# Projection and filler matmuls split from their evictions, the recurrence split from its group norm, y in a pool bank, block-diagonal state transitions

### What does this kernel compute?

```python
h = rmsnorm(x, g_pre[l]) * (1.0 + scale[:, None]) + shift[:, None]
proj = h @ w_in[l]
u_a, z_a, shifted, gate_a, gate_b = jnp.split(proj, split_in, axis=-1)
...
kk = kk / jnp.maximum(jnp.linalg.norm(kk, axis=-1, keepdims=True), 1e-12)
...
# wkv7, per token:
sa = jnp.einsum('bhvk,bhk->bhv', state, a_t)
state = (state * w_t[:, :, None, :] + sa[..., None] * b_t[:, :, None, :]
         + v_t[..., None] * k_t[:, :, None, :])
y = jnp.einsum('bhvk,bhk->bhv', state, r_t)
...
mu_o = jnp.mean(o, axis=-1, keepdims=True)
var_o = jnp.mean(jnp.square(o - mu_o), axis=-1, keepdims=True)
o = ((o - mu_o) * lax.rsqrt(var_o + LNX_EPS)).reshape(bsz, s, RWKV_WIDTH)
...
merged = (jax.nn.sigmoid(gate_a) * (y_a @ w_br_a[l])
          + jax.nn.sigmoid(gate_b) * (y_b @ w_br_b[l]))
out = merged @ w_out[l]
```

### What does the change do?

- `sP` becomes `sP1` (matmuls) and `sP2` (evictions), `sD` becomes `sD1` and `sD2`, `sE` becomes `sE1` and `sE2`, `sB_` becomes `sB1` (recurrence and y) and `sB2` (group norm). Marks let matmuls run at most two groups ahead of their evictions.
- `pBY` joins the pool as its fourth bank; y is summed in a bank taken after the recurrence of the step.
- The 64x64 transitions of two heads become one block-diagonal 128x128 matmul per chunk.
- The per-head factors are no longer spread to 512 columns in SBUF; a stride-0 weight spreads them in 16 matmuls of 64 output rows, in place of 8 of 128.
- The group norm subtracts the mean by accumulating into y's own bank; the two low-rank products of layer 0 are padded with zeros to 128 rows.
- Some copies move between VectorE and ScalarE; small sums and the conditioning products use columns of `pBU`.
- `v_tok`, `mRB`, `mRK` and `ZA` are doubled; `mP`, `Wi`, `zq` and one `yo` share other buffers.

```diff
-    POOLB = [("pb%d" % i, pb[i]) for i in range(3)]
+    POOLB = [("pb%d" % i, pb[i]) for i in range(3)] + [("pbY", BY)]
...
         def bcast_split(v, hl, vk, hk_):
-            o = hl.rearrange("p q (e j) -> p q e j", j=64)
-            vb3 = v.unsqueeze(2).to_broadcast([128, 8, 64])
-            k.act(o[:, 0, :, :], vb3, AF.Copy, [vk], [hk_])
-            k.tt(o[:, 1, :, :], vb3, o[:, 0, :, :], ALU.subtract, [vk, hk_], [hk_])
+            k.cp(hl[:, 0, :], v, [vk], [hk_])
+            k.tt(hl[:, 1, :], v, hl[:, 0, :], ALU.subtract, [vk, hk_], [hk_])
+
+        def bcast_mm(outf, hl, hk_, w):
+            for b in range(4):
+                for h in range(2):
+                    hs_ = slice(h * 64, h * 64 + 64)
+                    for q in range(2):
+                        j = 2 * b + h
+                        k.mm(outf(hs_, b), hl[:, q, j:j + 1].to_broadcast([128, 64]), ident, q == 0, q == 1, [hk_, "ident"], w)
...
+                        if gi >= 2:
+                            P.ctl("need", "Pe%d" % (gi - 2))
...
+                if l == 0:
+                    k.mm(H.v(W), lw[:, ps_], tw[:, ts_], True, True, ["lw", "lwz", "tw"], [H])
...
-                k.act(Wi, S_, AF.Exp, ["S"], ["Wi"], scale=C0)
+                k.act(S_, S_, AF.Exp, ["S"], ["S"], scale=C0)
...
-                k.ts2(kmod, tha, dc(l, DKA2 + p), dc(l, DOKA + p), ALU.mult, ALU.add, ["tha", dk], ["kmod"], fast=0.5)
+                k.act(kmod, tha, AF.Identity, ["tha", dk], ["kmod"], bias=dc(l, DOKA + p), scale=dc(l, DKA2 + p))
...
-                k.cp(ZA[:, :, 1, :], Fu[:, :, 64:128], FKEYS, ["ZAa"], eng="dve")
+                k.cp(ZA[:, :, 1, :], Fu[:, :, 64:128], FKEYS, [zak], eng="act")
...
-                k.cp(d_["DT"].rearrange("p (b a) x -> p a b x", a=2), Fp[:, :, :, 64:128], FKEYS, ["DT" + sk], eng="act")
+                for h in range(2):
+                    k.cp(DT4[hds(h), :, :, h * 64:(h + 1) * 64], Fp[hds(h), :, :, 64:128], FKEYS, ["DT" + sk], eng="act")
...
                 for c in range(8):
-                    for h in range(2):
-                        k.mm(BU[hds(h), 0:64], DT[hds(h), c, :], Hall[hds(h), c, :], True, True,
-                             ["DT" + sk, "Ha%d" % c + sk], ["pbU"])
+                    k.mm(BU[:, 0:64], DT[:, c, :], Hall[:, c, :], True, True, ["DT" + sk, "Ha%d" % c + sk], ["pbU"])
...
-                    k.cp(f_y, BY, ["pbY"], ["f_y"], eng="act")
-                    P.ctl("mark", "By%d" % si)
-                    k.cp(bxB, f_y, ["f_y"], ["bxB"], fast=0.5)
-                    k.mm(BU[:, 0:W], bdm, bxB, True, True, ["bdm", "bxB"], ["pbU"])
-                    k.tt(f_y, f_y, BU, ALU.subtract, ["f_y", "pbU"], ["f_y"])
-                    k.act(bxB, f_y, AF.Square, ["f_y"], ["bxB"])
+                    k.cp(bxB, Hy.v(W), [Hy], ["bxB"], eng="act")
+                    k.mm(Hy.v(W), bdm, bxB, False, True, ["bdm", "bxB"], [Hy], skip=True)
+                    k.act(bxB, Hy.v(W), AF.Square, [Hy], ["bxB"])
+                    k.cp(f_y, Hy.v(W), [Hy], ["f_y"], eng="act")
+                    P.ctl("free", Hy)
...
-                    H = Hold()
-                    P.ctl("alloc", H)
                     for j in range(16):
-                        k.mm(H.v(1, lambda a, j=j: a[:, j:j + 1]), dA[:, j * 128:(j + 1) * 128], condT[:, kt:kt + 1], True, True,
-                             ["dA", "condT"], [H])
+                        k.mm(BU[:, 96 + j:97 + j], dA[:, j * 128:(j + 1) * 128], condT[:, kt:kt + 1], True, True,
+                             ["dA", "condT"], ["pbU"])
...
-            lists = streams(*(f for i_, f in enumerate((sB_, sF, sE, sP, sA_, sD)) if ONLY is None or i_ in ONLY))
+            lists = streams(*(f for i_, f in enumerate((sB1,sF,sB2,sE1,sE2,sP2,sP1,sA_,sD2,sD1)) if ONLY is None or i_ in ONLY))
```

More of the change, by code:

```diff
@@ L403, in _cd, with mm @@
         return 0.165 + n / 960.0 * mult
-    def mm(self, out, lhsT, rhs, start, stop, r, w, mult=1.0):
-        self.P.op("pe", lambda e: e.matmul(rv(out), lhsT, rhs, start=start, stop=stop), r, w,
+    def mm(self, out, lhsT, rhs, start, stop, r, w, skip=False):
+        self.P.op("pe", lambda e: e.matmul(rv(out), lhsT, rhs, start=start, stop=stop, skip_group_check=skip), r, w,
                   cost=max(64.0, self._n(out)) / 2400.0 * (0.5 if lhsT.shape[0] <= 64 and lhsT.shape[1] <= 64 else 1.0),
@@ L567, in build_program @@
             k.cp(m[hs, :], mtmp[hs, hs], ["mtmp"], [mk_])
-    for (t_, v_, kk) in ((bd1, 1.0, "bd1"), (bdm, 1.0 / 64, "bdm")):
+    for (t_, v_, kk) in ((bd1, 1.0, "bd1"), (bdm, -1.0 / 64, "bdm")):
         k.memset(t_, 0.0, [kk])
@@ L712, in main_phase @@
         T = {}
+        T["lw2"] = A.take([128, 1024], BF16) if l == 0 else None
         def g_scan():
@@ L721, in g_scan @@
                 d_["z2"] = A.take([128, W], F32)
-                d_["DT"] = A.take([128, 8, 64], BF16)
+                d_["DT"] = A.take([128, 8, 128], BF16)
                 d_["OW"] = A.take([128, 8, 64], F32)
@@ L727, in g_scan @@
                 T[nm] = A.take([128, W], BF16)
-            for nm in ("kt_tok", "bt_tok", "v_tok"):
+            T["v_tok"] = [A.take([128, 4, 128], BF16) for _ in range(2)]
+            for nm in ("kt_tok", "bt_tok"):
                 T[nm] = A.take([128, 4, 128], BF16)
-            for nm in ("mRB", "mRK", "mP", "mAK"):
-                T[nm] = A.take([128, 8, 64], BF16)
-            for nm in ("XA", "ZA", "NP0", "NP1"):
+            for nm in ("mRB", "mRK"):
+                T[nm] = [A.take([128, 8, 64], BF16) for _ in range(2)]
+            T["mAK"] = A.take([128, 8, 64], BF16)
+            T["ZA"] = [A.take([128, 8, 128], BF16).rearrange("p u (a t) -> p u a t", a=2) for _ in range(2)]
+            for nm in ("XA", "NP0", "NP1"):
                 T[nm] = A.take([128, 8, 128], BF16).rearrange("p u (a t) -> p u a t", a=2)
@@ L736, in g_scan @@
             T["bxB"] = A.take([128, W], BF16)
-            T["yo"] = [A.take([128, W], BF16) for _ in range(2)]
+            T["yo"] = [A.take([128, W], BF16)]
             T["Hn"] = A.take([128, 64], F32)
@@ L893, in sP, with sP2 @@
                             load_pw(wi + NPW)
+                        P.ctl("mark", "Pm%s%d" % (nm, si))
+                    elif tb == 3 and wi + NPW < len(seq):
+                        load_pw(wi + NPW)
+        def sP2():
+            gi = 0
+            P.ctl("need", "prel")
+            for si in range(NSI):
+                p, tb = divmod(si, 4)
+                s_ = si % 2
+                full = isfull(tb)
+                for ni, nm in enumerate(names):
+                    if tb == 0:
+                        k.memset(cy[:, ni:ni + 1], 0.0, ["cy_" + nm])
+                    if ni < 2 or full:
+                        P.ctl("need", "Pm%s%d" % (nm, si))
+                        H = phs.setdefault((si, nm), Hold())
                         if si > 0:
@@ L906, in sP, with sE1, v3 @@
                     P.ctl("mark", "P%s%d" % (nm, si))
-        def sE():
+        def sE1():
+            for si in range(NSI):
+                p, tb = divmod(si, 4)
+                s_ = si % 2
+                full = isfull(tb)
+                d_ = ST[s_]
+                ts_ = slice(tb * W, (tb + 1) * W)
+                ps_ = slice(p * 128, (p + 1) * 128)
+                sk = "@%d" % s_
+                ar, Wt, bon, z2 = d_["ar"], d_["Wt"], d_["bon"], d_["z2"]
+                at = ar[:, 0, :].rearrange("p (c t) -> p c t", t=64)
+                rt = ar[:, 1, :].rearrange("p (c t) -> p c t", t=64)
+                Wv = Wt[:, :, 1:65]
+                def v3(x):
+                    return x.rearrange("p (c t) -> p c t", t=64)
+                if p == 0:
+                    P.ctl("need", "pre3")
+                H = Hold()
+                P.ctl("alloc", H)
+                if l == 0:
+                    k.mm(H.v(W), lw[:, ps_], tw[:, ts_], True, True, ["lw", "lwz", "tw"], [H])
+                else:
+                    k.mm(H.v(W), lw[0:64, ps_], tw[0:64, ts_], True, True, ["lw", "tw"], [H])
+                k.act(sg, H.v(W), AF.Tanh, [H, dk], ["sg"], bias=dc(l, DHW + p), scale=0.5)
+                P.ctl("free", H)
+                H = Hold()
+                P.ctl("alloc", H)
+                if l == 0:
+                    k.mm(H.v(W), T["lw2"][:, ps_], tw[:, ts_], True, True, ["lw2", "lw2z", "tw"], [H])
+                else:
+                    k.mm(H.v(W), lw[64:128, ps_], tw[64:128, ts_], True, True, ["lw", "tw"], [H])
+                k.act(tha, H.v(W), AF.Tanh, [H, dk], ["tha"], bias=dc(l, DHA + p), scale=0.5)
+                P.ctl("free", H)
+                k.ts2(sg, sg, 0.5, 0.5, ALU.mult, ALU.add, ["sg"], ["sg"], fast=0.5)
+                k.scan(S_, smask, sg, ["smask", "sg"], ["S"])
+                if si >= 2:
+                    P.ctl("need", "Bc%d" % (si - 2))
+                k.act(Wv, v3(S_), AF.Exp, ["S"], ["Wt" + sk], scale=-C0)
+                if si < 2:
+                    k.memset(Wt[:, :, 0:1], 1.0, ["Wt" + sk])
```

(155 more changed lines are left out.)

213 lines of the change are left out of this document (62 added, 151 removed).

### Where does the old version spend its time?

How to read it: one execution, slowest core, us unless ns; L and a number is a source line. 1 busy time by engine, 2 the same in 40 slices (tenths; PEclk the granted TensorE clock), 3 DMA queues, 4 the chain that set the end, 5 groups by cost and what they waited for, 6 DMA issues and landing times.

```text
span 4337.9 us, 105964 instructions; the slowest of 8 cores (4312.6 to 4337.9 us)
## 1 busy us (share of the span) xinstructions
PE 3672.8 (85%) x40212; PEld 1823.4 (42%) x40212; DVE 2619.1 (60%) x6047; ACT 1731.1 (40%) x3476; POOL 595.7 (14%) x833
## 2 busy tenths in 40 slices
PE   1159989889999999998799888799999999886788
PEld 1124444444444444443344333344444444442333
DVE  2246676666776667324455466577777777784445
ACT  1245455445545555421100133456655555551001
POOL 1111110101111010121000100122022112102110
PEclk9999999999999999999899899899999999997899
DMA  8743552635345231563355733354244424317483
GB/s 167 144 64 57 75 79 49 75 56 79 63 67 76 42 48 30 85 87 45 63 137 116 142 117 117 53 65 56 38 60 59 50 42 59 41 23 98 101 158 146
DMA packets 496118, 339.37 MB, mean 78 GB/s; under 512 B 357472, under 2 KB 466304, under 8 KB 487168
## 3 DMA queue, kind: packets, MB, share of 16 engines
q0 software_dynamic: 394512, 170.84, 34.1%
q1 hardware_dynamic: 101104, 161.74, 12.2%
HBM read 431.96 MB, written 71.32 MB: 116 GB/s over the span
## 4 chain that ended last, share of the span: by engine, by line
PE 68%; DVE 13%; issue 6%; DMA 6%; ACT 5%; DVEq 1%; POOL 1%; SPq 1%; ACTq 0%; POOLq 0%
PE pb L406 48%; PE pF L406 10%; ACT big L420 5%; DVE big L424 5%; PE pFC L406 4%; DVE big L436 4%; DMA big<-w_ada 3%; PE pBU L406 3%; PE pFC L411 1%; PE pBY L406 1%; DVE big L428 1%; DMA big<-w_out 1%; DMA big<-w_br_b 1%; DVEq L290 1%; DVE big L432 1%
## 5 line engine op out<-in xcount | busy, mean ns | idle before, releaser
L406 PE MATMUL pb<-big 128*128 128x512 bf16 (+2 forms) x10656 | 2592.7, 382 | 165.4 <-ACT big L420 32.8
L406 PEld LDWEIGHTS pb<-big 128*128 128x128 bf16 (+2 forms) x10656 | 941.3, 99 | 1234.0 <-issue 352.0
L420 ACT ACTIVATE big<-big 128x64 bf16<-128x64 f32 (+5 forms) x1160 | 560.0, 494 | 771.5 <-DVE big L436 436.9
L141 POOL DMA_DIRECT2D big<-w_in x648 | 483.9, 773 | 2380.4 <-PE pb L406 920.9
L406 PE MATMUL pF<-big 64*64 64x128 bf16 (+2 forms) x15080 | 621.2, 221 | 73.9 <-DVE big L424 44.0
L424 DVE TENSOR_TENSOR big<-big 128x512 bf16<-128x512 f32 (+8 forms) x800 | 464.8, 582 | 214.1 <-ACT big L420 159.8
L406 PEld LDWEIGHTS pF<-big 64*64 64x64 bf16 (+1 forms) x15080 | 394.2, 110 | 399.4 <-issue 281.9
L420 ACT ACTIVATE big<-pb 128x512 f32<-128x512 f32 (+1 forms) x456 | 219.7, 484 | 842.2 <-PE pb L406 796.2
L420 ACT ACTIVATE big<-pFC 128x512 bf16<-128x512 f32 (+1 forms) x655 | 388.9, 594 | 316.5 <-PE pFC L406 254.8
L424 DVE TENSOR_TENSOR big<-pF,big 128x512 bf16<-128x512 f32 (+1 forms) x495 | 341.0, 689 | 258.9 <-ACT big L420 149.5
L436 DVE SCALAR_TENSOR_TENSOR big<-big 128x64 f32<-128x64 f32 (+4 forms) x1216 | 396.6, 330 | 87.6 <-ACT big L420 12.5
(11 more groups left out here) (116 smaller groups left out, 1986.1 us busy)
## 6 DMA issues: line engine op xcount, KB each, us to landing
big<-w_in POOLq DMA_DIRECT2D x648, 128.0 KB, 4.3
big<-w_ada POOLq DMA_DIRECT2D x96, 512.0 KB, 8.0
big<-x SPq DMA_DIRECT2D x32, 1024.0 KB, 8.9
sgT<-big SPq DMA_DIRECT2D x192, 128.0 KB, 2.1
big<-sgT SPq DMA_DIRECT2D x192, 128.0 KB, 3.5
big<-w_out POOLq DMA_DIRECT2D x32, 512.0 KB, 18.3
xmid<-big SPq DMA_DIRECT2D x16, 1024.0 KB, 5.9
yabT<-big SPq DMA_DIRECT2D x96, 128.0 KB, 1.8
```

Of the source, the lines that this page charges most:

```text
L141: return e.dma_start(out=out, in_=in_)
L406: self.P.op("pe", lambda e: e.matmul(rv(out), lhsT, rhs, start=start, stop=stop), r, w, cost=max(64.0, self._n(out)) / 2400.0 * (0.5 if lh ...
L420: return e.activation(out=rv(out), in_=rv(in_), func=func, scale=scale, **kw)
```

### How fast was the old version?

| | before |
|---|---|
| median of 3 runs | 4340.43 us (4340.36 to 4344.63) |
| the profiled execution, its own time | 4339.45 us |
| its span, slowest core | 4337.9 us |
| PE busy | 3672.8 us, 85% |
| VectorE busy | 2619.1 us, 60% |
| ScalarE busy | 1731.1 us, 40% |
| GpSimd busy | 595.7 us, 14% |
| chain that ended last: PE, VectorE, issue, DMA, ScalarE | 68%, 13%, 6%, 6%, 5% |

### What was predicted before the run?

The prediction took TensorE to bound both main phases. From 4340 us it took 45 us of TensorE matmul time and 30 us of idle, giving 4265 us, 8 times in 10 between 4165 and 4340.

### Faster or slower?

The edit saved 4.2% of the run time.

The changed kernel takes 4157 to 4158 us: 0.9579 of the kernel before, 95% interval 0.9556 to 0.9602, so about 182 us less.

A forecast was written before the change was run, and what follows sets the result against it.

The forecast's parts named there:

- the side: Whole kernel: faster by over 0.2% at chance 0.75, within 0.2% at 0.07, slower at 0.18.
- The place: Both main phases: TensorE sets the time, busy 397 of 434 us in one stretch and 402 of 433 in another.
- the idle given back: TensorE waits in the two phases: about a tenth of some 300 us of idle regained, 30 us.
- The array term: TensorE's matmul time: cheaper transitions, dearer broadcasts and layer 0 padding, net about 45 us less.
- The broadcasts: 112 broadcasts: eight more matmuls each at up to 0.058 us add about 52 us, changes of shape about 12 more.
- The transitions: 512 chunks: a pair costs about 0.26 us, one block-diagonal matmul at most 0.058; saves about 100 us.
- Neither is the limit: VectorE loses about 3.5 us a step, ScalarE gains about 1.2; neither engine was held to limit the kernel.
- The feared slower end: Half-height broadcasts cost 0.1 us each, conditioning and small sums in the recurrence's bank stall TensorE, no idle regained: about 4390 us.

The follow-up runs named there:

- four pieces put back on VectorE: Changed kernel with kmod's scale-and-shift, half of ZA's copy, and group norm's y cast and mean subtraction back on VectorE: 4092.2 and 4098.0 us, ratio 0.9427.
- six streams: Changed kernel, ten streams fused to six (recurrence with group norm, elementwise halves, projections and fillers with evictions): 4266.6 us; also without fourth pool bank: 4234.4 us.

### Why was the prediction right about the side and wrong about the size?

**The main cause.** More than half of the gain comes from filler matmuls that may be placed before the evictions of the group ahead of them. With projections and fillers fused with their evictions again and all else kept, the changed kernel took 4251.6 us, 94 of the 182 us back; with matmuls and evictions still apart but one group at a time it took 4297.1 us, 140 back; with the fillers alone allowed a second group it took about 4128 us, less than the change itself. The scheduler fixes the order ahead of time, so a stall in PE's queue is filled only if a wide matmul free of that wait stands there. The waits show it: fused, the state updates of the recurrence waited 82 us for ScalarE in the two phases of core 0, in the changed kernel 32.

**The place was right.** The prediction said that TensorE sets the time in both main phases. On core 0 the phases lost 181 us, all of the change in span: 81 of PE's idle and 100 of its busy time. About 45 of the 100 are not less work but less time at the 1.2 GHz clock.

**The step that failed: the idle given back.** The prediction took 300 us of idle, said rightly that the order decides the waits ahead of scan matmuls, and gave back "about a tenth, 30 us", a share that it took from no measured wait. It measured 81, of which the split of projections and fillers gave 72. Such a wait costs TensorE nothing if other matmuls stand ahead of it, so the right measure was how many wide matmuls the order could move into the waits. They wait less now: the idle ahead of the scan's 64x64 products into `pF` fell from 20.6 to 10.2 us between 434 and 1736 us.

**A term that the sum did not have: the clock.** The prediction counted busy time as work. On core 0, PE was busy at 1.2 GHz for 221 us of the two phases before, and for 132 after; wide matmuls start 0.427 us apart there and 0.216 at 2.4 GHz (medians of the traces), so about 45 us came back in this way. With projections and fillers fused it was 189 us, so most of this came with the idle. Why the clock follows the idle no run here separates.

**The array term was about right, by parts that were not.** Forecast was 45 us less work on TensorE. PE's busy time fell by 100, and by 74 with projections and fillers fused; with half of the time at 1.2 GHz taken off, either is 55 to 58 us less. The broadcasts were priced at the full start-to-start time of a 128-column matmul, 64 us in all. Measured, 16 half-height ones take 0.57 us to the next start and about 0.11 to enter, against 0.46 for the eight of before: 112 times 0.22 is 25 us. They run at 0.036 us each, less than the 0.054 us that a quarter of a wide matmul's 0.217 makes, so pairs overlap. The Trainium skill, page "TensorEngine Tiling (Array Packing)", section "Key Properties", says that different tiles run in parallel and that changing the tiling mode drains TensorE; the trace agrees as far as it shows them: the overlap just named, and 0.11 us for going to another shape.

**The transitions were priced rightly one by one, and not in sum.** Pair against block-diagonal was forecast at 0.26 to 0.058 us for all 512 chunks, 100 us. One now holds the array for 0.03, but not every pair had cost that much. Of the 512 in the kernel before (core 0), 255 stood between two wide matmuls, without idle and at 2.4 GHz; 53 stood between other 64x64 products, where a pair takes 0.02 us to the next start, and some 110 more had such products on one side, which need the change of shape anyway. With the pairs put back PE's busy time rose by 37 us (about 57 with the clock taken off as above), and yet the kernel took 4154.8 us, the same: PE's idle fell by 49, with 39 us less on ScalarE and 31 us less waiting for it. The saving and the second copy of the transitions about cancel.

**"Neither is the limit" was too simple for ScalarE.** VectorE lost 186 us in the two phases and ScalarE gained 62. With four pieces put back on VectorE the kernel ran in 4092 and 4098 us, ratio to the kernel before 0.9427 (0.9364 to 0.949) against 0.9579 (0.9556 to 0.9602) for the change. So the moves cost the change some 60 us, though ScalarE was busy for only 53% of the phases and VectorE for 63%. Waits of TensorE for ScalarE, whose copies the next matmul of the scan needs, are 23 of the 45 us of idle that this run gave back. Another 20 are waits for DMA, and that these come from the pieces moved is not shown.

**The feared slower end did not come.** Its price of 0.1 us for a half-height broadcast matmul measured 0.036. It also held that conditioning products in the recurrence's bank would stall TensorE. They do wait 20.3 us for weights in PE's queue between 434 and 1736 us (core 7), but not for the bank: with four pieces back on VectorE, or with the fillers alone two ahead, the same products in the same bank do not wait for weights at all.

**What stays open:** some 20 us of the work saved, for 55 are more than 57 for the transitions less 25 for the broadcasts. By the same estimate layer 0 lost 38 us of work and layer 1 17, and the padded low-rank products are in layer 0, but they were not run alone. Open too are differences of some 30 us, which a new order alone can make: with six streams, dropping the fourth bank made the kernel 32 us faster, 4266.6 to 4234.4.

### What carries over to other kernels?

Where a scheduler fixes the order and TensorE has waits, give it independent matmuls before saving columns: a second filler group in flight, kept apart from its eviction, was worth more than any cheaper shape here. Count the banks first, since every group in flight holds one: with the fillers two ahead, three banks cost 45 us against four, and the same split put alone into the kernel before, with three banks, cost 840 us, for which the banks are the likely but untested reason. Split busy time by the granted clock before calling it work. And an engine's share of busy time does not say whether work may be moved to it; ask which engine's copies the next matmul waits for.

### What was not expected of the hardware?

- A 64-column matmul of full height between wide ones holds the array for 0.03 us, while two 64x64 ones in its place hold it for 0.15 and cost about 0.11 more for the change of shape.
- Sixteen 128-column matmuls of 64 output rows take 0.57 us to the next wide start, 0.036 each: as two halves of the array at once.
- With few fillers left beside the scan, the mean granted clock was 0.82 over 1413 us, with PE busy for 1033; in the changed kernel's layer 0, busy for 1641 of 1771, it was 0.97.
- Time at 1.2 GHz went with PE's idle: over both phases of core 0, 277 us with 324 of idle before, 203 with 243 after, 132 with 195 where the pairs were put back.
